# Routing of a two-layer mixture-of-experts step: the latent shift moved into the gathered copies, the first gather taken from float32 rows

### What is the reference?

```python
    h2 = rmsnorm(x, ln2_g) * (1 + sc2) + sh2
    x = x + g2 * hier_moe(h2, w_rg, b_rg, w_re, b_re, w_gate, w_up, w_down)

def hier_moe(h, w_rg, b_rg, w_re, b_re, w_gate, w_up, w_down):
    x = h.reshape(-1, D_MODEL)
    gl = (x @ w_rg).astype(F32) + b_rg.astype(F32)
    gp = jax.nn.softmax(gl, axis=-1)
    g_top = jnp.argmax(gl, axis=-1)
    el = ((x @ w_re).astype(F32) + b_re.astype(F32)).reshape(N, N_GROUPS, EXPERTS_PER_GROUP)
    top_v, top_i = lax.top_k(el[tok, g_top], TOP_K)
    w = jax.nn.softmax(top_v, axis=-1) * gp[tok, g_top][:, None]
    eid = g_top[:, None] * EXPERTS_PER_GROUP + top_i
    gates = jnp.sum(jax.nn.one_hot(eid, N_EXPERTS, dtype=F32) * w[..., None], axis=1)
    a = jax.nn.silu(jnp.einsum('nd,edf->nef', x, w_gate)) * jnp.einsum('nd,edf->nef', x, w_up)
    y = jnp.einsum('nef,efd->nd', a * gates[..., None].astype(a.dtype), w_down)
```

### Which lines change?

The shift of the latent tokens is no longer added to `h2`: as the selection columns gather it with the rows, it is added as a bias when ScalarE copies the gathered columns out of PSUM (`copy_gathered`). Only the context tile still gets a product with `shift_diag`, by the difference of the two shifts. For this only the first 128 columns of the summed squares and of `std` are needed. ScalarE writes `h2` as float32 rows, and the first gather multiplies these rows directly; ScalarE and VectorE write the two parts `h2_high` and `h2_low` after the first gather, for the later ones. All transposes of the gained features stand behind the logits' product instead of partly before it, and seven of eight router products stand ahead of the token sums. In the router's comparisons some operations on three tiles become three fused operations, one for each tile, and fewer of them follow one another.

```diff
...
@@ -897,10 +900,9 @@
                 pool.wait_ge(ly.shift_sum_ready, ly.number + 1)
-                for j in range(2):
-                    pool.tensor_tensor(shift_diag[:, j], ident[:, None, :].broadcast_to((P, KT, P)),
-                                       modT[:, d, 24:32, j, None].broadcast_to((P, KT, P)), ALU.mult
-                                       ).then_inc(ly.shifts_ready, 1)
+                pool.tensor_tensor(shift_diag, ident[:, None, :].broadcast_to((P, KT, P)),
+                                   shift_over[:, :, None].broadcast_to((P, KT, P)), ALU.mult
+                                   ).then_inc(ly.shifts_ready, 1)
                 pool.wait_ge(ly.kv_stored, 16)
@@ -1231,18 +1233,19 @@
                             begin(("h2", 3 * (k // 4) + t))
-                        pe.matmul(p[:, (k % 4) * P:(k % 4 + 1) * P], hT[:, k, t * P:(t + 1) * P], ident, is_transpose=True,
-                                  start=(k % 4 == 0), stop=False, skip_group_check=True)
+                        whole = t > 0 and k % 4 == 3
+                        mm = pe.matmul(p[:, (k % 4) * P:(k % 4 + 1) * P], hT[:, k, t * P:(t + 1) * P], ident,
+                                       is_transpose=True, start=(k % 4 == 0), stop=whole, skip_group_check=True)
+                        if whole:
+                            done(mm, ("h2", 3 * (k // 4) + t))
 
                 begin("lgT")
-                for k in range(4):
+                for k in range(KT - 1):
                     route(k)
-                for k in range(2):
-                    turn_gained(k)
                 sums = begin("sums")
@@ -1255,9 +1258,7 @@
                 sum_tokens(0)
-                for k in range(4, KT):
-                    mm = route(k)
-                done(mm, "lgT")
+                done(route(KT - 1), "lgT")
                 for t in (1, 2):
@@ -1267,21 +1268,18 @@
                 done(mm, "lg")
-                sum_squares(1)
-                for k in range(2, KT):
+                p = begin(("ss", 1))
+                for k in (0, KT - 1):
+                    mm = pe.matmul(p[:, 0:P], mean, squares[1][:, k, 0:P], start=(k == 0), stop=(k == KT - 1))
+                done(mm, ("ss", 1))
+                for k in range(KT):
                     turn_gained(k)
                 bk.wait_drained(pe, ("ss", 1))
-                pe.wait_ge(ly.shifts_ready, 2 * ly.number + 2)
-
-                def add_shift(upper):
-
-                    for t in range(TILES):
-                        i = 3 * upper + t
-                        done(pe.matmul(ps[bk.bank(("h2", i))][:, :], std[:, t * P:(t + 1) * P],
-                                       shift_diag[:, 0 if t == 0 else 1, upper * 4:upper * 4 + 4, :].rearrange("p k n -> p (k n)"),
-                                       start=False, stop=True, skip_group_check=True), ("h2", i))
-
-                add_shift(0)
+                pe.wait_ge(ly.shifts_ready, ly.number + 1)
+                for upper in range(2):
+                    done(pe.matmul(ps[bk.bank(("h2", 3 * upper))][:, :], std[:, 0:P],
+                                   shift_diag[:, upper * 4:upper * 4 + 4, :].rearrange("p k n -> p (k n)"),
+                                   start=False, stop=True, skip_group_check=True), ("h2", 3 * upper))
                 p = begin("rank")
@@ -1296,16 +1294,16 @@
                 done(ranks(3, 1, ones, 2, False, True), "rank")
-                add_shift(1)
-
-                def gather(p, selected, n):
-
-                    for k in (n,) if isinstance(n, int) else n:
+
+                def gather(p, selected, n, parts_of_h2=(h2_high, h2_low)):
+
+                    for k in n:
                         out = p[:, (k - n[0]) * selected[0].shape[1]:(k - n[0] + 1) * selected[0].shape[1]]
                         for t in range(TILES):
-                            for part in (h2_high, h2_low):
+                            for part in parts_of_h2:
                                 mm = pe.matmul(out, part[:, t, features(k)], selected[t],
-                                               start=(t == 0 and part is h2_high), stop=(t == 2 and part is h2_low))
+                                               start=(t == 0 and part is parts_of_h2[0]),
+                                               stop=(t == 2 and part is parts_of_h2[-1]))
                     return mm
@@ -1315,7 +1313,7 @@
                     at = selected_at(0)
-                    done(gather(p, [sel_r[:, t, at:at + P] for t in range(TILES)], range(4 * x, 4 * x + 4)), ("gA", x))
+                    done(gather(p, [sel_r[:, t, at:at + P].bitcast(F32) for t in range(TILES)], range(4 * x, 4 * x + 4), (h2,)), ("gA", x))
 
@@ -1523,6 +1521,9 @@
                         pe.wait_ge(ly.sel_ready, (2, 4, 5)[part])
+                        if part == 0:
+                            pe.wait_ge(ly.h2_high_ready, 3 * ly.number + 3)
+                            pe.wait_ge(ly.h2_low_ready, 3 * ly.number + 3)
                         n = 8 if part == 0 else 4
@@ -1632,7 +1633,7 @@
                     p = full_of(("ss", 1))
-                    drain(("ss", 1), act.activation(std[:], p[:, 0:NT], ACT.Sqrt, bias=eps))
+                    drain(("ss", 1), act.activation(std[:, 0:P], p[:, 0:P], ACT.Sqrt, bias=eps))
 
@@ -1807,16 +1808,24 @@
                 act.wait_ge(ly.rstd_ready, ly.number + 1)
-                for i in range(6):
+                for i in (1, 2, 0, 4, 5, 3):
                     p = full_of(("h2", i))
-                    act.activation(h2_high[:, i % 3, (i // 3) * 512:(i // 3 + 1) * 512], p[:, :], ACT.Copy,
-                                   scale=token_rstd[:, i % 3:i % 3 + 1]).then_inc(ly.h2_high_ready, 1)
+                    drain(("h2", i), act.activation(h2[:, i % 3, (i // 3) * 512:(i // 3 + 1) * 512], p[:, :], ACT.Copy,
+                                                    scale=token_rstd[:, i % 3:i % 3 + 1]))
                 act.wait_ge(ly.rexp_in, ly.number + 1)
 
+                def copy_gathered(k, cols, p):
+
+                    return act.activation(xg[:, k, cols], p, ACT.Identity, bias=modT[:, L, 24 + k, 1:2])
+
                 for x in range(2):
                     p = full_of(("gA", x))
-                    drain(("gA", x), act.copy(xg[:, 4 * x:4 * x + 4, 384:512], p[:, :].rearrange("p (k n) -> p k n", k=4)))
+                    for k in range(4):
+                        ins = copy_gathered(4 * x + k, slice(384, 512), p[:, features(k)])
+                    drain(("gA", x), ins)
+                for t in range(TILES):
+                    act.copy(h2_high[:, t, :], h2[:, t, :]).then_inc(ly.h2_high_ready, 1)
                 act.wait_ge(ly.jobs_ready, ly.number + 1)
...
@@ -1866,11 +1877,11 @@
                             if part == 0:
-                                ins = act.copy(xg[:, x, 0:384 + JOB_SIZE], p[:, 0:384 + JOB_SIZE])
+                                ins = copy_gathered(x, slice(0, 384 + JOB_SIZE), p[:, 0:384 + JOB_SIZE])
                             else:
                                 start = 256 * (part - 1)
-                                ins = act.copy(xg[:, 2 * x:2 * x + 2, start:start + 256],
-                                               p[:, :].rearrange("p (k n) -> p k n", k=2))
+                                for k in range(2):
+                                    ins = copy_gathered(2 * x + k, slice(start, start + 256), p[:, k * 256:(k + 1) * 256])
                             drain(("gB", part, x), ins)
...
@@ -2223,9 +2236,9 @@
                                                                 rbias[:, None, :].broadcast_to((P, 2, 20)), ALU.add))
-                    residual(("wo", m), 16, m, full_of(("wo", m)))
                     if m > 0:
                         sum_square(1, m - 1)
+                    residual(("wo", m), 16, m, full_of(("wo", m)))
                 bk.wait_drained(dve, ("wo", KT - 1))
@@ -2238,17 +2251,20 @@
                 p = full_of("lg")
-                drain("lg", dve.tensor_tensor(logits, p[:, 0:60].rearrange("p (t n) -> p t n", t=3), wide(token_rstd, 20),
-                                              ALU.mult))
+                for t in range(TILES):
+                    ins = dve.scalar_tensor_tensor(logits[:, t], p[:, t * 20:(t + 1) * 20], token_rstd[:, t:t + 1],
+                                                   shift_bias[:, t], ALU.mult, ALU.add)
+                drain("lg", ins)
                 bk.wait_drained(dve, "lg")
-                link(dve.tensor_tensor(logits, logits, shift_bias, ALU.add))
                 gl, el = logits[:, :, 0:4], logits[:, :, 4:20]
                     link(dve.tensor_reduce(best, values, AX.X, ALU.max))
-                    link(dve.tensor_tensor(onehot, values, wide(best, n), ALU.is_equal))
-                    link(dve.tensor_tensor(onehot, onehot, cst[:, None, prio:prio + n].broadcast_to((P, 3, n)), ALU.mult))
+                    for t in range(TILES):
```

(52 more changed lines are left out.)

### Where does the old version spend its time?

One profiled execution on the slowest core, in us unless ns is written; L12 is line 12 of the kernel. 1 busy time (PEld: TensorE's weight loads), 2 busy tenths in 40 slices (PEclk: granted clock), 3 DMA queues, 4 the chain that ended last, 5 costly groups with the idle time before them and its releaser, 6 DMA issues.

```text
span 1084.8 us, 15490 instructions
## 1 busy us (share of the span) xinstructions
PE 1035.5 (95%) x6128; PEld 571.5 (53%) x6128; DVE 369.2 (34%) x1101; ACT 255.2 (24%) x565; POOL 28.4 (3%) x40
## 2 busy tenths in 40 slices
PE   3899999999999999999989999999899999999996
PEld 2446655686565435544444565557656544445444
DVE  3232033266271323213352300525726232312335
ACT  2310022253223101111143001333533211111114
POOL 0000000001000000000010000000100000000001
PEclk9999999999999999999999999999999999999998
DMA  9935452297539999999952344525451999999981
GB/s 381 409 117 225 181 205 69 79 422 287 232 144 398 398 421 421 406 408 422 400 233 78 156 165 155 233 79 228 180 233 45 406 385 421 420 412 406 423 340 59
DMA packets 36681, 300.46 MB, mean 277 GB/s; under 512 B 4256, under 2 KB 4512, under 8 KB 6272
## 3 DMA queue, kind: packets, MB, share of 16 engines
q1 hardware_dynamic: 34992, 293.37, 66.6%
q0 software_dynamic: 1616, 6.07, 1.5%
HBM read 296.27 MB, written 3.15 MB: 276 GB/s over the span
## 4 chain that ended last, share of the span: by engine, by line
PE 91%; DVE 4%; DMA 2%; issue 1%; ACT 1%; DVEq 0%; SPq 0%; ACTq 0%
PE ps L1484 20%; PE ps L1021 18%; PE ps L1540 10%; PE ps L1031 10%; PE ps L1192 8%; PE ps L1307 5%; PE ps L955 4%; PE ps L1334 3%; PE ps L1336 2%; DMA xT<-in_x 1%; PE ps L1280 1%; DMA ring<-in_w_mod 1%; PE ps L1164 1%; PE ps L1364 1%; DVE xT L2206 1%
## 5 line engine op out<-in xcount | busy, mean ns | idle before, releaser
L1021 PE MATMUL ps<-ring,hT 128*128 128x512 f32 (+1 forms) x480 | 196.1, 566 | 2.4 <-DVE hT L1967 1.4
L1484 PE MATMUL ps<-ring,arena 128*64 128x512 f32 x576 | 178.5, 593 | 2.8 <-issue 2.8
L1021 PEld LDWEIGHTS ps<-ring,hT 128*128 128x128 f32 x480 | 90.1, 190 | 101.0 <-issue 93.2
L1484 PE MATMUL ps<-slot,arena 128*64 128x512 f32 x336 | 123.2, 593 | 0.0
L2206 DVE SCALAR_TENSOR_TENSOR xT<-ps,modT,xT 128x128 f32<-128x128 f32 (+1 forms) x288 | 97.4, 411 | 64.7 <-PE ps L1192 55.5
L1031 PE MATMUL ps<-hT,ring 128*128 128x384 f32 x320 | 105.5, 488 | 0.0
L1484 PEld LDWEIGHTS ps<-ring,arena 128*64 128x64 f32 x576 | 56.4, 137 | 76.3 <-issue 76.3
L1192 PE MATMUL ps<-mixT,ring 128*128 128x384 f32 x256 | 83.4, 487 | 1.6 <-ACT mixT L1807 1.6
L1031 PEld LDWEIGHTS ps<-hT,ring 128*128 128x128 f32 x320 | 60.1, 190 | 41.9 <-issue 2.1
L1540 PE MATMUL ps<-ring,arena 128*64 128x512 f32 x256 | 78.9, 596 | 0.0
L2460 DVE TENSOR_TENSOR hT<-ps,arena 128x512 f32<-128x512 f32 x16 | 11.1, 692 | 187.8 <-PE ps L1484 187.8
(11 more groups left out here) (356 smaller groups left out, 1168.5 us busy)
## 6 DMA issues: line engine op xcount, KB each, us to landing
ring<-in_w_mod SPq DMA_DIRECT2D x23, 2048.0 KB, 11.3
ring<-in_w_up SPq DMA_DIRECT2D x38, 1024.0 KB, 12.0
ring<-in_w_gate SPq DMA_DIRECT2D x34, 1024.0 KB, 9.8
ring<-in_w_down SPq DMA_DIRECT2D x32, 1024.0 KB, 15.0
ring<-in_w_in SPq DMA_DIRECT2D x13, 2048.0 KB, 8.8
slot<-in_w_gate SPq DMA_DIRECT2D x24, 1024.0 KB, 9.5
slot<-in_w_down SPq DMA_DIRECT2D x22, 1024.0 KB, 12.7
slot<-in_w_up SPq DMA_DIRECT2D x18, 1024.0 KB, 13.1
```

Source lines behind the costliest of these rows:

```text
L1021: mm = pe.matmul(p[:, 0:n], hT[:, k, t * P:(t + 1) * P], w[:, k, c0:c0 + n], start=(k == 0), stop=(k == KT - 1))
L1484: mm = pe.matmul(out[which][64 * s:64 * s + 64, :], xg[:, k, cols[s]], w[i][:, k % 4, :], start=(k == 0), stop=(k == KT - 1))
```

### How fast was the old version?

| | |
|---|---|
| median of 3 runs | 1086.4 us (1084.15 to 1089.44) |
| the profiled execution's own time, and its span | 1087.14 us, 1084.8 us |
| TensorE busy, granted clock | 95% of the span, 0.995 |
| VectorE, ScalarE, GpSimd busy | 34%, 24%, 3% |
| chain that ended last, by engine | TensorE 91%, VectorE 4%, DMA 2% |
| end of the output product, start of the first expert's product, layer 1 | 295.9 us, 315.57 us |
| start of the router's shifts, start of the first expert's product, layer 2 | 824.76 us, 836.56 us |
| DMA share from 296 to 306, 306 to 316, 316 to 331 us | 0.15, 0.00, 0.97 |

### What happened to the run time?

New time over old: 0.998, so close to no change.

| | before | after |
|---|---|---|
| median of 20 runs | 1087.26 us (1083.47 to 1090.32) | 1085.09 us (1083.15 to 1086.75) |
| ratio, 95% interval | | 0.998 [0.997, 0.9989] |
| span of the profiled execution | 1084.8 us | 1083.0 us |
| mean granted clock of that execution | 0.995 | 0.992 |
| start of the first expert's product, layer 1 and 2 | 315.57, 836.56 us | 315.61, 836.91 us |

The account below looks back on a forecast made before the run. TensorE was taken to bound the stage from output product to first expert, 19.7 us a layer. Of roughly 4.4 us removed, 3.7 us a layer would be kept, 7.5 us over both, giving 1079 us (1075.5 to 1083.5).

Parts of the forecast that it names:

- The work removed: TensorE between output product and first expert: shift products about 3.5 us less, summed squares about 0.9 us less.
- The logits about 1.1 us sooner, as no transposes stand ahead of them: Router on TensorE: sums and logits about 1.1 us sooner, with the transposes moved behind the logits.
- From logits to membership 4.9 us instead of 5.25: VectorE's routing: fused comparisons take it from 5.25 to 4.9 us, with membership at about 304.0.
- Ranks and selection, from membership to the gather, 2.5 us (304.0 to 306.5): Before the first gather: ranks 1.2 us, ending at 305.3, then selection 0.24 and 0.70 us, ending at 306.5.
- The gather keeps its price: First gather on TensorE: 24 float32 products, two passes each, cost the same as 48 passes of 5.31 us.
- the idle time of about 1 us: TensorE ahead of the first gather: idle about 1 us, as the routing becomes the later input.
- The sum: Gather starts near 306.5 instead of 310.26, so 3.7 us a layer, 7.5 us over both.
- the strongest way to a slower time: Later gathers held up over 6 us a layer by split and biased copies, about 1091 us; slower had chance 0.06.

### Why was the prediction wrong?

The forecast was 1079 us (1075.5 to 1083.5): the first expert starting 3.7 us earlier in each layer. The kernel took 1085.09 us, 2.2 us less than before, and the first expert started 0.04 us later in layer 1 and 0.35 us later in layer 2.

**What the measured gain is.** The main cause of the 2.2 us lies outside the change's own stage: a stop of 1.80 us behind a branch in the second layer's experts went away because TensorE's code became shorter and its later instructions moved. The kernel before, with nothing but 100 waiting instructions put at TensorE's start, where it stands idle anyway, took 1081.6 us instead of 1087.2, and its two stops (2.06 and 1.80 us) were gone. So the place of the code decides; that TensorE waits there for code to be fetched is inferred. The changed kernel with its code moved in the same way took 1081.1 us: at a like place of the code the two differ by 0.5 us, which their intervals don't separate. The stage itself became 0.38 us longer in each layer: 20.04 us from the end of the output product to the first expert's product, where it was 19.66.

**The work removed: right, but it was not on the path it was counted on.** The prediction took some 3.5 us of shift products and 0.9 us of squares off TensorE. They did go (the shifts that are left take 1.88 us, the squares 0.69), but the gather could not follow, as the prediction itself said: the routing became the later input. Its start was forecast at 306.5 us and came at 308.39. Three terms make up these 1.9 us:

- *The logits about 1.1 us sooner, as no transposes stand ahead of them* (1.3 us in its sum). They came 0.36 us sooner (VectorE begins with them at 300.10 instead of 300.46 us), and by no more than the whole stage was shifted. Counted from the end of the output product, the logits' product ends 4.51 us later in the kernel before (295.91 to 300.42) and 4.50 us later in the kernel after (295.57 to 300.07). The transposes ahead of it had filled a wait: the token sums need the last square, which ScalarE ends at 296.90 us, 1.3 us behind the output product. Now router products stand in that wait, and the last of them and the sums follow it as before; the two router products left there take 0.76 us, where eight took 0.78.
- *From logits to membership 4.9 us instead of 5.25.* It took 5.55 us (300.10 to 305.65). The estimate took the fused comparisons to be shorter than the steps they replace. They take 0.18 us each, and from the first of three to the next step it is 0.56 us (302.87 to 303.43), where the two that they replace took 0.48 us (303.09 to 303.57). With the two-step form put back, the gather starts 0.3 us sooner behind the logits.
- *Ranks and selection, from membership to the gather, 2.5 us (304.0 to 306.5).* They took 2.74 us (305.65 to 308.39): the ranks 1.50 us, where the forecast had 1.2.

Together the gather starts 1.9 us earlier (308.39 against 310.26), of which 0.34 us is a shift of the whole stage, instead of 3.7.

**The gather keeps its price: wrong in the profiled execution.** It took 7.22 us instead of 5.31. Not for its float32 rows: at a granted clock of 1.00 the same gather takes 5.60 us. The clock stood at 0.50, the lower of its two levels (1.2 GHz instead of 2.4), from about 309 to 312 us. Ahead of that TensorE had stood idle for 0.85 us in front of the ranks and for 1.12 us in front of the gather, where before it had worked without a gap. The prediction foresaw the idle time of about 1 us and gave it no price. With one product of 128x512 without use in each of the two waits the clock stayed at 1.00 in both layers of the profile, and the median was 1077.2 us against 1081.1 without them, with intervals that overlap. That the waits bring the fall isn't settled. With the two-step comparisons, and waits 0.3 us shorter in all, one execution kept the clock in both gathers and another in one of two, and that kernel was as fast (1077.7 us) as the one kept busy. In one execution of the changed kernel with moved code the clock fell at 300 us over the transposes too, ahead of which TensorE had worked through the router's small products with no gap over 0.07 us. Over all profiles the first gather ran into the lower clock in 5 of 8 cases with a wait in front of it, in none of 6 of the kernel before and its edits, and in none of 2 with TensorE kept busy. Shown is the price, 1.6 us for a gather at the lower clock, within one execution; what brings the fall stays open.

**The sum.** In layer 1 the start 1.9 us earlier and the gather 1.9 us longer cancel to +0.04 us. What the prediction called the strongest way to a slower time, the split and the biased copies behind the gather, cost nothing: from the first expert's product to the second gather it takes 15.34 us (315.61 to 330.95), before 15.33 us (315.57 to 330.90).

### What carries over to other kernels?

An order that looks wasteful may fill a wait: before moving work off a path, see in the chain what the work behind it waits for. A path shortened on TensorE until another engine ends last brings idle time, and that may cost twice: as the wait and, in 5 of 8 gathers here, as a lower clock for the products behind it. With a difference of a few microseconds and a branch over a block of code, compare the two kernels at the branch first: adding instructions that do nothing, at an idle place, tells the place of the code from the change. A single profile can hold a lower clock at other places too, so that two profiled spans compare only with their clocks side by side.

### What did the runs show of the hardware?

A taken branch over a code block cost 2.06 and 1.80 us of TensorE in the kernel before, 1.98 and 0 us in the changed one, and nothing with 100 or 132 instructions more ahead of it. The page's section on DMA queues has one for instructions:

```profile
q8 instruction: 52, 0.85, 0.3%
```

That is 52 packets of 16 KB (0.85 MB / 52). The Trainium skill, page "Runtime: NRT & Kernel Launch", section "Instruction fetch mechanics", says that an engine's code is fetched in order in blocks of 16 KiB, and that a taken branch to a block that is not loaded waits until it is fetched; the trace agrees in the size of the packets and in stops at the branch that come and go with the place of the code. A packet of this queue moves beside the second layer's branch in both kernels; it begins between 926 and 927 us before and between 927 and 928 us after, the second without a stop; that a stop ends as its code arrives isn't shown.

The granted clock took two values in these rows, 0.50 and 1.00, with values between them only in a stretch in which it changed. That agrees with the Trainium skill, page "TensorE: Matmul & The Clock Gate", Part 1, by which the gate passes the clock at one of two levels, 1.2 or 2.4 GHz. A gather of the same 48 products took 7.22 us where the lower level fell into it and 5.59 us where it didn't. The clock also fell away from the gathers: in the kernel before between the two layers, with 0.50 from 552 to 554 us, though not in the profile of the kernel kept busy. Instructions that only wait, on a semaphore that is already satisfied, took 0.106 us each where TensorE had nothing queued; 34 of them a layer, put behind queued products in the kernel before, added no time: the gather followed the shifts without a gap.
